# One 128x128 matmul on zeros behind the four raw matmuls of a tile of x

## The chip, the cores and the metric

The kernel runs on all 8 NeuronCores of one Trainium2 chip, cores 0 to 3 on one die and 4 to 7 on the other. Every core runs the same program on its own 256 prompt rows and 4 sample rows, and no core waits for another. The metric is the device time of the slowest core, in microseconds (us). TensorE (PE) has two halves in the profile, the matmuls (PE) and the weight loads (PEld). The other engines are VectorE (DVE), ScalarE (ACT), GpSimd (POOL) and SyncE (SP), whose queue issues all DMAs.

## What is computed

One decoder layer over a hidden width of 1024, in float32. Only the first projection matters for the change; the rest is shortened.

```python
def decoder_layer(x, pos0, pool_buf, conv_buf, short_buf, g_mix_pre, ...):
    h = rms_norm(x, g_mix_pre)                 # x * rsqrt(mean(x^2) + eps) * g
    z = h @ w_in                               # 1024 -> 2048, feeds four mixers
    y_a, nb_pool = pool_mixer(z[..., :gw], ...)
    y_b, nb_conv = conformer_conv(z[..., gw:3 * gw], ...)   # p * sigmoid(gate), conv of 31 taps
    y_c, v_rows = chunk_spatial_gating(z[..., 3 * gw:5 * gw], ...)
    y_d, nb_short = short_gated_conv(z[..., 5 * gw:], ...)
    o = jnp.concatenate([y_a, y_b, y_c, y_d], axis=-1) @ w_out
    x = x + rms_norm(o, g_mix_post)
    f = rms_norm(x, g_ffn_pre)
    f = jnp.square(jax.nn.relu(f @ w_up)) @ w_down
    return x + rms_norm(f, g_ffn_post), ...
```

## The kernel before

Channels lie on the 128 partitions and token rows in the free dimension. x comes as `K` = 8 tiles of 128 channels by `NX` = 290 columns (30 rows of history, 256 prompt rows, 4 sample rows). The weights come as chunks of 1024 x 128: 16 for the input projection, 8 for the output projection, 32 up and 32 down. Nearly all of them are split on the chip into two float32r parts, `w_hi` (ScalarE, line 445, function `hi`) and `w_lo` (VectorE or GpSimd, line 275, function `make_lo`), and multiplied in three matmuls per tile (lines 851 to 853). The first four chunks (`NATIVE` = 4: two for `gate`, two for `p`) are not split. They are multiplied "raw", in plain float32, straight from the landed data: `raw_chunk(c)[:, k, :]` by `y[:, k, :]`, where `y` (in the profile `y_mix`) is tile k of x times the norm's gain, made by VectorE at line 617 and announced by `xg_ready`. The four results grow in four PSUM banks over k = 0 to 7. That double loop at line 918 is the part that the change touches.

The order on each engine is the order in which the code is written; there is no scheduler. TensorE's program begins with 13 matmuls of 128x128 on a constant tile (`keep_warm`, line 900), then runs the double loop. Inside it stand two small pieces: at k = 6 before chunk 3 three matmuls of one column each (`mean_square`, line 884), which sum the squares of x, and at k = 7 before chunk 1 three matmuls of 128, 128 and 34 columns (`spread`, line 893), which copy the root into the bank `side[1]`. ScalarE takes it from there as `r_bc`. After the loop come the split chunks 4 to 15 with the mixers' small matmuls between them, the output projection, the up projection and the down projection.

The last matmul of each raw chunk counts up `chunk_done`. Two things wait for it: VectorE, which evacuates the four banks (lines 628 and 634), and SyncE. A pair of chunks is one DMA of 1 MB, and the landing space has four slots, the first two of which are the room of the raw chunks inside `first_sb`. So SyncE stops at pair 4, the third of these DMAs, with

```python
                if p == NRAW:
                    sp.wait_ge(chunk_done, NATIVE)
```

(lines 299 and 300) until the raw loop is through, and everything later in its queue stands behind that: pair 4, four small tables of the gating mixer, pair 5 and so on. Later pairs wait for the `w_lo` of the chunks whose slot they take (line 303).

`v_sb` is a small buffer of the gating mixer, `[128, 3, 256]`. GpSimd clears its last third at line 344, which raises `pool_init` to 6.

Of the kernel before, what the change touches and what calls it, by code (L numbers as in the profile page):

```python
# [22 lines left out]
P = 128  # L23
# [11 lines left out]
NCH = NPR // P  # L35
# [23 lines left out]
NATIVE = 4  # L59
# [5 lines left out]
TAPS_LEAD = 2  # L65
WARM = (13, 2, 6)
EARLY_UP = 6
Y_STEPS = [slice(0, 2), slice(2, 4), slice(4, 6), slice(6, 7), slice(7, 8)]
NBLK = 3
STAT, VAR = 300, 320  # L70
# [12 lines left out]
def build_program():  # L83
    nc = bass.Bass("TRN2", target_bir_lowering=False)
    PE, DVE, SC, GP = nc.tensor, nc.vector, nc.scalar, nc.gpsimd
# [23 lines left out]
    def sb(name, shape, dt=F32, to=es):  # L109
        return to.enter_context(nc.sbuf_tensor(name, shape, dt))  # L110

    def sem(name):
        return es.enter_context(nc.semaphore(name))
# [34 lines left out]
    v_sb, v_n = sb("v_sb", [P, NCH + 1, GW], to=p1), sb("v_n", [P, NCH + 1, GW], to=p1)  # L148
# [17 lines left out]
    side = [es.enter_context(nc.psum_tensor(f"side{i}", [P, 512], F32)) for i in range(2)]  # L166
# [7 lines left out]
    pool_init, sguw_causal = sem("pool_init"), sem("sguw_causal")  # L174
# [52 lines left out]
    def psum(name, i):  # L227
        return bank[OUT[name, i] % NBANK]
# [16 lines left out]
    def raw_chunk(c):  # L245
        slot, half = (c // 2) % NRAW, c % 2
        if slot < NATIVE // 2:
            return first_sb[:, :, NX + (2 * slot + half) * P:NX + (2 * slot + half + 1) * P]
        return raw[:, slot - NATIVE // 2, :, half * P:(half + 1) * P]
# [36 lines left out]
    with es, nc.Block() as block:  # L286

        @block.sync
        def _(sp):
# [8 lines left out]
            for p in range(NATIVE // 2 + 1, NCHUNK // 2):  # L298
# [19 lines left out]
                if p == UP0 // 2 + 2:  # L318
# [8 lines left out]
                    sp.dma_start(chunkv_d, gamma[:, :]).then_inc(small_out, 16)  # L327
            for i, rows in enumerate(Y_STEPS):
                sp.wait_ge(y_ready, i + 1)
                sp.dma_start(y_d[:, rows, :], xsq[:, rows, 0:NTK]).then_inc(y_out, 16)  # L330
            sp.wait_ge(small_out, 16 * 7)
            sp.wait_ge(y_out, 16 * len(Y_STEPS))

# [103 lines left out]
        def _(act):  # L437
            def hi(c):

                if c >= NCHUNK:  # L440
                    return
                wait_raw(act, c)
                if c >= NATIVE + NSLOT:
                    act.wait_ge(chunk_done, c - NSLOT + 1)
                SC.activation(w_hi[:, c % NSLOT, :, :], raw_chunk(c), ACT.Copy).then_inc(hi_ready, 1)  # L445
# [91 lines left out]
            for m in range(K):  # L537
                act.wait_ge(chunk_done, OUT0 + m + 1)
                SC.activation(y[:, m, 0:NTK], psum("o", m)[:, 0:NTK], ACT.Square).then_inc(o_squared, 1)
                if m < EARLY_UP:  # L540
                    hi(UP0 + m)
# [7 lines left out]
            SC.activation(root[:, :], side[0][:, STAT:STAT + NBLK], ACT.Sqrt, bias=eps[:, :]).then_inc(x1_root, 1)  # L549
            for c in range(UP0 + EARLY_UP, UP0 + NSLOT - 1):  # L550
                hi(c)
# [25 lines left out]
        def _(dve):  # L577
            def lo(c):

                if c >= NCHUNK:  # L580
                    return
                wait_hi(dve, c)
                make_lo(DVE, c).then_inc(lo_ready, 1)
# [181 lines left out]
            for m in range(K):  # L765
                dve.wait_ge(o_squared, m + 1)
                DVE.tensor_scalar(xsq[:, m, 0:NTK], psum("o", m)[:, 0:NTK], col("mix_post", m), None, op0=ALU.mult)\
                    .then_inc(o_gained, 1)
                if 0 < m <= EARLY_UP:
                    lo(UP0 + m - 1)  # L770
# [33 lines left out]
            DVE.reciprocal(root[:, :], root[:, :]).then_inc(x1_r, 1)  # L804
            for c in range(UP0 + EARLY_UP, UP0 + NSLOT):
                lo(c)
# [29 lines left out]

            for i in range(len(Y_STEPS) + 1):
                if i < len(Y_STEPS):
                    rows = Y_STEPS[i]
                    DVE.tensor_tensor(xsq[:, rows, 0:NTK], xsq[:, rows, 0:NTK],  # L840
                                      over_tiles(side[1][:, 0:NTK], rows.stop - rows.start), op=ALU.mult).then_inc(f_scaled, 1)
                if i > 0:
                    rows = Y_STEPS[i - 1]
                    dve.wait_ge(f_scaled, i)
# [4 lines left out]
        def _(pe):  # L849
# [22 lines left out]
            def in_projection(c, name, t, n0):  # L872
                pe.wait_ge(*lo_turn(c))
                wait_bank(pe, name, t)
                weight_chunk(c, psum(name, t)[:, 0:NX - n0], xg_hi[:, :, n0:NX], xg_lo[:, :, n0:NX])

            def mean_square(squares, first, done=None):

                for b, (block, _) in enumerate(blocks(squares.shape[1])):
                    mm = PE.matmul(side[0][:, STAT + b:STAT + b + 1], squares[:, block], rms_ones[:, 0:1],  # L884
                                   start=first and b == 0, stop=done is not None and b == NBLK - 1)
                if done is not None:
                    mm.then_inc(done, 1)

            def spread(n, root_inv, done):

                pe.wait_ge(root_inv, 1)
                for b, (_, new) in enumerate(blocks(n)):
                    mm = PE.matmul(side[1][:, new], root[:, b:b + 1].broadcast_to([P, P]), ident[:, P - (new.stop - new.start):P],  # L893
                                   start=True, stop=True)
                mm.then_inc(done, 1)

            def keep_warm(n, to=side[0]):

                for _ in range(n):
                    PE.matmul(to[:, 0:P], rms_ones[:, :], rms_ones[:, :], start=True, stop=True)  # L900
# [2 lines left out]
            pe.wait_ge(pool_init, 2)  # L903
            keep_warm(WARM[0])

            for k in range(K):
                pe.wait_ge(xg_ready, k + 1)
                for c in range(NATIVE):
                    if k == 0 and c == T:
                        pe.wait_ge(second_in, 16)  # L910
                    if k == K - 2 and c == NATIVE - 1:
                        pe.wait_ge(x_sum, K - 1)
                        mean_square(sq_sum[:, :], True, x_ms)
                    if k == K - 1 and c == 1:
                        pe.wait_ge(pool_init, 8)
                        spread(NX, x_r, x_spread)
                    out = psum("gate", c) if c < T else psum("p", c - T)
                    last = PE.matmul(out[:, 0:NX], raw_chunk(c)[:, k, :], y[:, k, :], start=(k == 0), stop=(k == K - 1))  # L918
                    if k == K - 1:
                        last.then_inc(chunk_done, 1)  # L920
            for t in range(T):
                in_projection(4 + t, "v", t, HC)
            for t in range(T):
# [4 lines left out]
            for i in range(NCH + 1):  # L928
                n = P if i < NCH else NSM
                wait_bank(pe, "rows", i)  # L930
                for t in range(T):
                    last = PE.matmul(psum("rows", i)[0:n, t * P:(t + 1) * P], v_rows[:, t, i * P:i * P + n], centre[:, :],
                                     start=True, stop=True)
# [18 lines left out]
            for t in range(T):  # L952
                wait_bank(pe, "gating", t)
                out = psum("gating", t)
                for h in range(2):
                    a, hd = h * HEAD, 2 * t + h
                    w = slice(hd * HEAD, (hd + 1) * HEAD)
                    for i in range(NCH):
                        PE.matmul(out[a:a + HEAD, i * P:(i + 1) * P], v_n[:, i, w], sguw[:, hd, :], start=True, stop=True)
                    last = PE.matmul(out[a:a + HEAD, NPR:NTK], v_n[0:NSM, NCH, w], sguw[0:NSM, hd, 0:NSM],  # L960
                                     start=True, stop=True)
# [84 lines left out]
            for k in range(K):  # L1046
                pe.wait_ge(x1_hi, k + 1)
                for i in range(FIRST_UP):
                    for w in (w_hi, w_lo):
                        PE.matmul(psum("up", i)[:, 0:NTK], w[:, (UP0 + i) % NSLOT, k, :], xg_hi[:, k, HC:NX],  # L1050
                                  start=k == 0 and w is w_hi, stop=False)
                pe.wait_ge(x1_lo, k + 1)
                for i in range(FIRST_UP):
                    last = PE.matmul(psum("up", i)[:, 0:NTK], w_hi[:, (UP0 + i) % NSLOT, k, :], xg_lo[:, k, HC:NX],
                                     start=False, stop=k == K - 1)
# [8 lines left out]
            for m in range(K):  # L1064
                wait_bank(pe, "f", m)
                for q in range(Q):
                    c = DN0 + Q * m + q
# [93 lines left out]
```

## Time and profile before

| what | us |
|---|---|
| time before, median of 2 runs | 311.12 (310.52 to 311.73) |
| the profiled execution, its own time | 311.44 |
| its span on the slowest core, core 1 | 309.9 |
| spans of the other cores | 303.2 to 309.6 |
| TensorE matmul busy, core 1 | 287.2 (93%) |
| VectorE, ScalarE, GpSimd busy, core 1 | 174.9, 149.2, 76.9 |

The span runs from the first to the last instruction of a core; the remaining 1.5 us of the profiled execution lie around it. Rows of the trace give times from the start of the span. A float32 matmul stands in the trace as two records, so that the 32 raw matmuls are 64 records. Records of TensorE overlap each other, since one is drained while the next one streams; what a matmul costs in a stream is therefore read from the distance between starts, and not from its duration.

### The profile page before, as it was taken

Reading aid. Unit: us, or ns where it says so; the run is one execution under the profiler, and the core shown is the slowest. Engines: PE = TensorE matmul, PEld = TensorE weight load, DVE = VectorE, ACT = ScalarE, POOL = GpSimd, SP = SyncE. Lnnn points to the kernel's source line nnn. Section 1 sums busy time; section 2 is a strip of 40 time slices with the busy share of each in tenths; the row PEclk is TensorE's granted clock in tenths of the full one; section 3 lists DMA queues with packets and bytes.
Section 4 is the critical chain, followed back from the end, with each engine's and each line's share of the span. In section 5 each row is a group of like instructions: output and inputs, shape, how many; then the busy total and the mean of one; then the engine's idle time right before and its main releaser. Section 6 shows DMA issues by size and latency. Waiting matters only on the chain.

```text
span 309.9 us, 6431 instructions; the slowest of 8 cores (303.2 to 309.9 us)
## 1 busy us (share of the span) xinstructions
PE 287.2 (93%) x2274; PEld 280.5 (91%) x2274; DVE 174.9 (56%) x304; ACT 149.2 (48%) x260; POOL 76.9 (25%) x71
## 2 busy tenths in 40 slices
PE   8999995998997999999999999999999999999930
PEld 8789995998996989999999999999999999999930
DVE  0557927965559792898666666664344445420051
ACT  2456359553386353898556556554443443320010
POOL 2348797599968050000000000000000000000000
PEclk9999999999999799999999999999999999999975
DMA  6997997134567860399754754757546452000017
GB/s 141 282 277 155 299 315 242 42 135 137 158 128 90 240 217 2 137 250 288 237 179 139 228 177 141 227 180 258 151 169 232 142 188 87 0 2 0 2 38 100
DMA packets 31518, 49.68 MB, mean 160 GB/s; under 512 B 3576, under 2 KB 27648, under 8 KB 28800
## 3 DMA queue, kind: packets, MB, share of 16 engines
q1 hardware_dynamic: 31488, 49.28, 54.1%
q8 instruction: 19, 0.31, 0.4%
q14 instruction: 11, 0.09, 0.1%
HBM read 48.11 MB, written 1.17 MB: 159 GB/s over the span
## 4 chain that ended last, share of the span: by engine, by line
PE 74%; issue 6%; DVE 6%; DMA 4%; POOL 3%; ACT 2%; SPq 1%; DVEq 0%; ACTq 0%; POOLq 0%
PE bank L851 21%; PE bank L853 21%; PE bank L852 21%; PE bank L918 5%; DMA raw<-w 4%; PE side L900 2%; POOL sq_sum L425 2%; PE side L884 1%; PE side L893 1%; DVE side L596 1%; DVE xg_lo L778 1%; ACT v_n L486 1%; DVE xsq L840 1%; POOL w_lo L275 1%; DVE first_sb L788 1%
## 5 line engine op out<-in xcount | busy, mean ns | idle before, releaser
L851 PE MATMUL bank<-xg_hi,w_hi 128*128 128x260 f32 (+2 forms) x328 | 94.0, 286 | 3.7 <-ACT v_n L486 3.7
L853 PE MATMUL bank<-xg_hi,w_lo 128*128 128x260 f32 (+2 forms) x328 | 93.4, 285 | 0.0
L852 PE MATMUL bank<-xg_lo,w_hi 128*128 128x260 f32 (+2 forms) x328 | 93.0, 284 | 0.0
L853 PE MATMUL bank<-u_hi,w_lo 128*128 128x260 f32 x256 | 72.3, 283 | 0.0
L851 PE MATMUL bank<-u_hi,w_hi 128*128 128x260 f32 x256 | 72.3, 282 | 0.0
L852 PE MATMUL bank<-u_lo,w_hi 128*128 128x260 f32 x256 | 72.1, 282 | 0.0
L851 PEld LDWEIGHTS bank<-xg_hi,w_hi 128*128 128x128 f32 x328 | 62.1, 189 | 4.2 <-issue 4.1
L852 PEld LDWEIGHTS bank<-xg_lo,w_hi 128*128 128x128 f32 x328 | 62.2, 190 | 0.1
L853 PEld LDWEIGHTS bank<-xg_hi,w_lo 128*128 128x128 f32 x328 | 61.9, 189 | 0.0
L445 ACT ACTIVATE w_hi<-raw 128x1024 fp32r<-128x1024 f32 x44 | 46.2, 1053 | 22.2 <-PE bank L853 19.8
L445 ACT ACTIVATE w_hi<-first_sb 128x1024 fp32r<-128x1024 f32 x40 | 41.8, 1055 | 26.8 <-PE bank L853 19.1
L275 DVE TENSOR_TENSOR w_lo<-raw,w_hi 128x1024 fp32r<-128x1024 f32 x33 | 40.5, 1227 | 17.0 <-ACT w_hi L445 16.8
L851 PEld LDWEIGHTS bank<-u_hi,w_hi 128*128 128x128 f32 x256 | 48.2, 188 | 0.0
L853 PEld LDWEIGHTS bank<-u_hi,w_lo 128*128 128x128 f32 x256 | 48.1, 188 | 0.0
L852 PEld LDWEIGHTS bank<-u_lo,w_hi 128*128 128x128 f32 x256 | 48.1, 188 | 0.0
L275 DVE TENSOR_TENSOR w_lo<-first_sb,w_hi 128x1024 fp32r<-128x1024 f32 x32 | 39.5, 1236 | 14.4 <-ACT w_hi L445 14.4
L275 POOL TENSOR_TENSOR w_lo<-raw,w_hi 128x1024 fp32r<-128x1024 f32 x11 | 26.2, 2397 | 5.8 <-ACT w_hi L445 5.6
L559 ACT ACTIVATE square_u<-relu_u 128x260 f32<-128x260 f32 x32 | 13.5, 423 | 28.3 <-DVE relu_u L821 27.3
L821 DVE SCALAR_TENSOR_TENSOR relu_u<-bank,r_bc 128x260 f32<-128x260 f32 x32 | 13.5, 425 | 20.8 <-PE bank L853 20.8
L596 DVE SCALAR_TENSOR_TENSOR side<-g_ext,first_sb,side 128x256 f32<-128x256 f32 x58 | 24.3, 482 | 0.2
L851 PE MATMUL bank<-y_hi,w_hi 128*128 128x260 f32 x64 | 18.6, 290 | 1.1 <-DVE y_lo L742 1.1
L275 POOL TENSOR_TENSOR w_lo<-first_sb,w_hi 128x1024 fp32r<-128x1024 f32 x8 | 17.5, 2194 | 3.0 <-ACT w_hi L445 3.0
(152 smaller groups left out, 349.8 us busy)
## 6 DMA issues: line engine op xcount, KB each, us to landing
raw<-w SPq DMA_DIRECT2D x21, 1024.0 KB, 6.6
first_sb<-w SPq DMA_DIRECT2D x20, 1024.0 KB, 7.5
first_sb<-first SPq DMA_DIRECT2D x7, 401.0 KB, 9.5
raw<-w SPq DMA_DIRECT2D x2, 512.0 KB, 13.1
y<-xsq SPq DMA_DIRECT2D x3, 260.0 KB, 5.3
first_sb<-first SPq DMA_DIRECT2D x1, 328.0 KB, 3.5
y<-xsq SPq DMA_DIRECT2D x2, 130.0 KB, 6.2
sguw_sb<-sguw SPq DMA_DIRECT2D x1, 256.0 KB
```

Of the source, the lines that this page charges most:

```text
L275: return eng.tensor_tensor(w_lo[:, c % NSLOT, :, :], raw_chunk(c), w_hi[:, c % NSLOT, :, :].bitcast(F32), op=ALU.subtract)
L425: GP.tensor_tensor(sq_sum[:, 0:NTK], y[:, 0, 0:NTK] if m == 1 else sq_sum[:, 0:NTK], y[:, m, 0:NTK], op=ALU.add)\
L445: SC.activation(w_hi[:, c % NSLOT, :, :], raw_chunk(c), ACT.Copy).then_inc(hi_ready, 1)
L486: SC.activation(v_n[n, i, w], psum("rows", i)[n, w], ACT.Copy, scale=v_root[n, 4 * i + h:4 * i + h + 1])\
L559: SC.activation(square_u[:, i % 2, :], relu_u[:, i % 2, :], ACT.Square).then_inc(u_squared, 1)
L596: DVE.scalar_tensor_tensor(out=out, in0=g_ext[:, t, k:k + NPR], scalar=col("conv_w", t * CONV_W + k), in1=side[t][:, 0:NPR], op0=ALU.mult, ...
L821: DVE.scalar_tensor_tensor(out=relu_u[:, i % 2, :], in0=psum("up", i)[:, 0:NTK], scalar=0.0, in1=r2_bc[:, 0:NTK], op0=ALU.max, op1=ALU.mul ...
L851: PE.matmul(out, a_hi, b_hi, start=first, stop=False)
L852: PE.matmul(out, a_hi, b_lo, start=False, stop=False)
L853: return PE.matmul(out, a_lo, b_hi, start=False, stop=last)
L900: PE.matmul(to[:, 0:P], rms_ones[:, :], rms_ones[:, :], start=True, stop=True)
L918: last = PE.matmul(out[:, 0:NX], raw_chunk(c)[:, k, :], y[:, k, :], start=(k == 0), stop=(k == K - 1))
```

## The change

Inside the raw loop TensorE gets one more matmul behind the fourth chunk (c = 3) of a tile: 128x128, float32, both operands from the cleared third of `v_sb`, result into `side[1]`, which is written again in full by `spread` before anyone reads it. It stands in the `elif` of the test for the last tile, so it is there for k = 0 to 6 and not for k = 7: seven matmuls in all. Ahead of the loop TensorE waits for `pool_init` 6, the clearing of `v_sb`. No other engine's program changes.

```diff
@@ -65,6 +65,7 @@
+REST_AFTER = (NATIVE - 1,)
@@ -903,6 +904,7 @@
             pe.wait_ge(pool_init, 2)
             keep_warm(WARM[0])
 
+            pe.wait_ge(pool_init, 6)
             for k in range(K):
                 pe.wait_ge(xg_ready, k + 1)
                 for c in range(NATIVE):
@@ -918,6 +920,8 @@
                     last = PE.matmul(out[:, 0:NX], raw_chunk(c)[:, k, :], y[:, k, :], start=(k == 0), stop=(k == K - 1))
                     if k == K - 1:
                         last.then_inc(chunk_done, 1)
+                    elif c in REST_AFTER:
+                        PE.matmul(side[1][:, 0:P], v_sb[:, NCH, 0:P], v_sb[:, NCH, P:2 * P], start=True, stop=True)
```

TensorE's program from its start to the end of the raw loop, before. L900 are the warm-up matmuls, L918 the raw ones, L884 `mean_square` and L893 `spread`:

```order
L900 MATMUL side<-rms_ones 128x128 x13
L918 MATMUL bank<-y_mix,first_sb 128x290 x27
L884 MATMUL side<-rms_ones,sq_sum 128x1 x3
L918 MATMUL bank<-y_mix,first_sb 128x290 x2
L893 MATMUL side<-ident,root 128x128 x2
L893 MATMUL side<-ident,root 128x34
L918 MATMUL bank<-y_mix,first_sb 128x290 x3
```

The same stretch of TensorE's program after the change, where L920 are the raw matmuls, L924 the new one, L885 `mean_square` and L894 `spread`; the rows left out repeat the pair of L920 x4 and L924 for k = 1 to 5:

```order
L901 MATMUL side<-rms_ones 128x128 x13
L920 MATMUL bank<-y_mix,first_sb 128x290 x4
L924 MATMUL side<-v_sb 128x128
...
L920 MATMUL bank<-y_mix,first_sb 128x290 x3
L885 MATMUL side<-rms_ones,sq_sum 128x1 x3
L920 MATMUL bank<-y_mix,first_sb 128x290
L924 MATMUL side<-v_sb 128x128
L920 MATMUL bank<-y_mix,first_sb 128x290
L894 MATMUL side<-ident,root 128x128 x2
L894 MATMUL side<-ident,root 128x34
L920 MATMUL bank<-y_mix,first_sb 128x290 x3
```

Six of the seven stand ahead of `mean_square`, the seventh stands between it and `spread`, and nothing else has moved.

## Rows read from the trace of the kernel before

**Rows 1.** The page: busy time, and TensorE's granted clock and DMA in 40 slices

```profile
PE 287.2 (93%) x2274; PEld 280.5 (91%) x2274; DVE 174.9 (56%) x304; ACT 149.2 (48%) x260; POOL 76.9 (25%) x71
...
PEclk9999999999999799999999999999999999999975
DMA  6997997134567860399754754757546452000017
```

**Rows 2.** Timeline of TensorE's matmuls: start, us, what, records, idle before

```profile
1.46 5.89 PE L900 MATMUL side<-rms_ones 128*128 128x128 f32 x26 [1.46 <-POOL head_mean L338]
7.14 13.51 PE L918 MATMUL bank<-y_mix,first_sb 128*128 128x290 f32 x54
```

**Rows 3.** Chain that ended last, in order of time: start us, us, what

```profile
7.34 13.30 PE bank L918 x54
20.64 0.56 PE side L884 x6
21.21 1.09 PE bank L918 x4
22.30 0.59 PE side L893 x6
22.89 1.56 PE bank L918 x6
24.52 0.55 SPq L304
...
28.07 0.55 SPq L304
28.77 13.90 DMA raw<-w
...
43.78 1.04 ACT w_hi L445
44.82 0.80 ACT v_sb L478 x3
...
49.19 2.46 ACT v_n L486 x12
```

**Rows 4.** Timeline of the weight loads (PEld), around the two small pieces

```profile
20.24 0.88 PEld L884 LDWEIGHTS side<-rms_ones,sq_sum 128*128 128x128 f32 x6
...
21.96 0.81 PEld L893 LDWEIGHTS side<-ident,root 128*128 128x128 f32 x6
```

**Rows 5.** Instructions on tile side: duration ns min/median/max

```profile
L900 PE MATMUL side<-rms_ones x26: 421/421/553, 1.5 to 6.9; 128*128 128x128 f32 x26
...
L893 PE MATMUL side<-ident,root x6: 197/275/278, 22.1 to 22.6; 128*128 128x128 f32 x4, 128*128 128x34 f32 x2
```

**Rows 6.** Timeline of DVE: the gained tiles 1 to 3 of x

```profile
8.22 0.37 DVE L617 TENSOR_SCALAR y_mix<-first_sb 128x290 f32<-128x290 f32 x1 [3.15 <-DMA first_sb<-first]
...
10.50 0.37 DVE L617 TENSOR_SCALAR y_mix<-first_sb 128x290 f32<-128x290 f32 x1 [1.54 <-DMA first_sb<-first]
...
11.42 0.37 DVE L617 TENSOR_SCALAR y_mix<-first_sb 128x290 f32<-128x290 f32 x1 [0.19 <-DMA first_sb<-first]
```

**Rows 7.** Waits of TensorE on core 6: us in total, times, longest

```profile
PE bank L851 <- ACT v_n L486: 3.6, 1, 3.6
...
PE bank L918 <- DVE y_mix L617: 1.0, 1, 1.0
```

**Rows 8.** Waits of the DMA queue (SP), whole span

```profile
SPq L300 <- PE bank L918: 4.0, 1, 4.0
```

**Rows 9.** Windows, core 1: busy of each engine, granted clock, DMA share, GB/s

```profile
22.00:24.00 2.00, 2.00 (x13) 1.75 (x12) 0.43 (x2) 1.51 (x3) 1.34 (x1) 1.00 0.62 158
24.00:26.00 2.00, 2.00 (x17) 1.92 (x16) 1.01 (x3) 1.99 (x5) 1.65 (x2) 1.00 0.33 79
...
30.00:35.00 5.00, 5.00 (x43) 5.00 (x43) 5.00 (x15) 2.01 (x2) 2.68 (x2) 1.00 0.97 264
...
130.00:200.00 70.00, 70.00 (x580) 70.00 (x579) 50.35 (x81) 45.62 (x82) 0.00 (x0) 1.00 0.64 198
```

**Rows 10.** Windows 100 to 110 of core 1, then 100 to 110 of core 3

```profile
100.00:110.00 10.00, 8.85 (x58) 8.42 (x58) 7.74 (x16) 3.34 (x9) 2.44 (x4) 0.83 0.92 245
...
100.00:110.00 10.00, 9.95 (x58) 9.71 (x59) 6.52 (x14) 3.34 (x9) 1.96 (x3) 0.69 0.96 269
```

**Rows 11.** Spans and mean granted clock of cores 1, 4 and 6

```profile
core 1: 309.9 us, clock 0.975
...
core 4: 303.2 us, clock 0.981
...
core 6: 307.5 us, clock 0.969
```

## The prediction

> **What bounds the kernel now.** I began with the list of cores, since the slowest one sets the time: core 1, 309.9 us, while core 4 needs 303.2 [rows 11]. The busy times put TensorE first by far, 93% of core 1's span against 56% for VectorE [rows 1]. That is an average, so the question is what sets the pace in the stretch that the change touches, from about 7 to 24 us.
>
> There the timeline of TensorE has 54 records of the raw matmuls in 13.51 us, in one piece, with no idle time noted before them [rows 2]. In the chain that ended last the same piece is 13.30 us, that is 0.246 us a record and 0.49 us a raw matmul [rows 3]. TensorE reaches tile 1 at 7.34 + 8 x 0.246 = 9.31, tile 2 at 11.28 and tile 3 at 13.25. VectorE has those tiles ready at 8.22 + 0.37 = 8.59, at 10.87 and at 11.79 [rows 6]. The smallest slack is 0.41 us, so on core 1 the loop never waits for x. TensorE itself is the bound of this stage.
>
> What hangs on its end? The chain goes on from the last raw matmul, at 24.45, to the DMA queue at 24.52, to the issue at 28.07 and to a load that lands at about 42.7; then to ScalarE's split, the squares of v and the scaling of v [rows 3]. The queue had waited 4.0 us for just that matmul [rows 8], and the DMA engines had nearly run dry meanwhile: 0.62 and 0.33 busy from 22 to 26 us, but 0.97 at 30 to 35 [rows 9]. So the weight stream of the mixers starts with the end of the raw loop and is then limited by itself. VectorE's side (banks, gate, taps) hangs on the same matmuls. From 130 us on TensorE is busy for all of its 70 us window [rows 9] and gives nothing back. I find no stretch that would make up for a late end of the raw loop.
>
> **The change, step by step.** Seven float32 matmuls of 128x128 are added, and a wait.
>
> The wait for the cleared buffer costs nothing: TensorE comes to it after the warm-up, at about 7.1 us [rows 2], and it asks only for one more of the short clears that GpSimd makes one behind the other; TensorE's own first wait, for the second of them, ended at 1.46 [rows 2]. Were GpSimd five microseconds late, the wait would bite; nothing points there.
>
> The price of one such matmul in a stream. *By columns*: a 290-column raw matmul takes 2 x 13.30 / 54 = 0.493 us, so 128 columns are 0.493 x 128 / 290 = 0.217. *From below*: the three matmuls of one column took 0.56 us together [rows 3], 0.187 each, though they stream almost nothing. Each brings its own 128x128 weights, and that load is the floor. *From the side*: `spread` is three matmuls, two of exactly the new shape and one of 34 columns, in 0.59 us [rows 3], 0.197 each; if the narrow one cost the floor of 0.187, the wide ones cost 0.20. *From above*: the weight loads of `spread` cover 0.81 us [rows 4], 0.27 a matmul. I take 0.22, near the value by columns, since that shape streams and loads for nearly the same time and one of the two is always a little late. Seven are 7 x 0.22 = 1.54 us, with bounds of 7 x 0.187 = 1.31 and 7 x 0.27 = 1.89. A bound far above that is the price at the lower clock. The warm-up matmuls have this shape too, and 26 records took 5.89 us [rows 2], 0.45 a matmul; their duration of 421 ns against 275 for the same shape in `spread` [rows 5] says that they ran at 1.2 GHz and the later ones at 2.4. (The first slices of the clock row read 9 all the same [rows 1]; there the durations are the better witness.) Seven at that price would be 3.2 us.
>
> What lies on the path. On core 1 all seven: the slack of each tile only grows when TensorE comes later. On core 6 TensorE waited 1.0 us once for a tile of x [rows 7]; the matmul that stands directly ahead of that wait lies in it, which leaves six, 1.32 us. The six that stand ahead of `mean_square` delay the sum of squares, the root and so `r_bc` by 1.32 us; the seventh is in the time in which ScalarE and VectorE make the root. All of VectorE's evacuations start 1.3 to 1.5 us later, and the DMA queue is released 1.54 us later. I cost the landing of pairs 4 and 5 and of what follows at the same shift, because the DMA engines idle before it today. The result goes into `side[1]`, which is rewritten by `spread` in order on the same engine, so no wait is added there. Two records per matmul make 14 more records, 2288 in all.
>
> Sum on the profiled execution: 311.44 + 1.54 = 312.98. The median before is 0.32 lower than that execution, so 311.12 + 1.54 = 312.66, and I say **312.7 us**, 0.5% slower. A measurement of this kernel can tell about 2% (6.2 us) from no change, and this lies well inside.
>
> **A rule that speaks for the change.** The granted clock is at 1.00 in the windows of the stage [rows 9], and 0.246 us a record holds from tile 0 to tile 6 without a change of pace [rows 3]. So in this run nothing limited TensorE there and zeros can't relieve anything. The Trainium skill, page "TensorE: Matmul & The Clock Gate", section Part 1, describes a peak-current limiter that takes a whole die to 13/16 of the clock once three of its cores run dense matmuls, and says that all-zero operands don't trip it. By that rule all eight cores would be limited before and seven resting matmuls could win something back; by the rows the term is nought. The trace has no such level here.
>
> **The rivals.**
>
> *A, hidden by late tiles.* If the input comes later on the slowest core, more of the seven fall into waits for x. For: core 6 already waits 1.0 us [rows 7], and the slack of tile 2 on core 1 is only 0.41. Against: from tile 3 on the slack is 1.46 us and grows. With three of seven hidden, 4 x 0.22 = 0.88 and 312.0 us.
>
> *B, relief.* The zeros lower the load, and a stretch of lower clock that stands in the trace today goes away. There is one on the way from the output projection to the up projection: 0.83 in the window 100 to 110 on core 1 and 0.69 on core 3 [rows 10]. A half-rate share of 0.17 in 10 us is 3.4 us at 1.2 GHz and costs at most 1.7 us. Then 312.7 - 1.7 = 311.0. Against: that stretch lies 80 us behind the zeros and right behind waits of TensorE. What the time would be if the current rule were at work is the same kind of gain, out of the raw loop itself, and the rows leave it no size.
>
> *C, one more stretch at half clock.* The waits in the middle shift against the stretches of lower clock. Core 6 waited 3.6 us for the scaled v [rows 7], nearly what core 1 did, and has the lower mean clock, 0.969 against 0.975 [rows 11]. If the slowest core gets one such stretch more, of the size of core 1's, it is 312.7 + 1.7 = 314.4.
>
> *D, over 2% slower.* Matmuls on zeros between the raw ones let the clock fall to 1.2 GHz inside the raw loop. The loop is 17.1 us long (7.34 to 24.45), and each microsecond of it at half clock becomes two, so at worst 311.1 + 17.1 + 3.2 = 331.4. It decides over 2% from the point where more than 4.7 us of the loop's work (6.2 - 1.5) runs at half rate. Against: TensorE is never idle in the loop, and the clock rose to its upper level during, or right after, 5.9 us of matmuls of this very shape [rows 2, 5], so this shape keeps it up; and the new ones are 7 x 0.22 = 1.5 of 18.7 us. For: those had a constant other than zero, and no row shows zeros.
>
> **How the numbers follow.** Forecast 0.73, A 0.11, B 0.06, C 0.08, D 0.02. The range has to hold the forecast with its price bounds (1.31 to 1.89), the scatter of the runs before (310.52 to 311.73) and A: from 310.52 + 0.88 = 311.4 at the low end, which I widen to 311.1 so that it takes in most of B, up to 311.73 + 1.89 = 313.6, widened to 314.5 for C. Outside are D, the rest of B and some scatter of C, together under 2 in 10. Chances: faster by over 2% 0.01, within 2% 0.96, slower by over 2% 0.03, which is D and a little for two of C's stretches together with something unseen.
>
> **What the changed kernel's profile would show.** If I am right: no idle time of TensorE in the raw loop of the slowest core; the distance from the fourth raw matmul of a tile to the first of the next grows by 0.22 us; the raw loop ends at 25.9 to 26.1 us; the queue's wait for it grows from 4.0 to about 5.5; pair 4 is issued at about 26.1; later pieces of the chain are all some 1.5 us later, and the down projection has the same length. Wrong in price: the distance grows by 0.19 or 0.27. A would show as waits for the gained tile in the raw loop, B and C as a changed number of stretches with a clock under 1.00 between 40 and 110 us, D as raw records twice as far apart. What would make the forecast wrong altogether is a slack in the weight stream after 24 us that I don't see: then the loop ends 1.5 us later, and the load that ends at 42.7 lands at the same time as before.

## The result, and the profile after

The changed kernel takes 311.96 us in the median of 34 executions (310.73 the lowest), the kernel before 311.1 in the median of 33 (310.08 the lowest). The ratio is 1.0028 with a 95% interval of 1.0018 to 1.0038, so the change costs 0.87 us (0.56 to 1.18). It is slower, as forecast, and by less than the 1.54 us of the sum. On the chips that the experiments further down ran on, groups of cores spent part of the span at a granted clock of 0.81, in the kernel before as in all others, so the whole-chip times there are not compared with these, and the experiments are read on the cores that kept their clock.

TensorE's timeline on core 4, the slowest core of the changed kernel, is in the same form as [rows 2]:

```profile
1.44 5.75 PE L901 MATMUL side<-rms_ones 128*128 128x128 f32 x26 [1.44 <-POOL head_mean L339]
7.03 2.12 PE L920 MATMUL bank<-y_mix,first_sb 128*128 128x290 f32 x8
8.98 0.38 PE L924 MATMUL side<-v_sb 128*128 128x128 f32 x2
9.20 2.12 PE L920 MATMUL bank<-y_mix,first_sb 128*128 128x290 f32 x8
...
21.55 0.72 PE L885 MATMUL side<-rms_ones,sq_sum 128*128 128x1 f32 x6
...
25.34 0.50 PE L852 MATMUL bank<-xg_hi,w_hi 128*128 128x260 f32 x1
```

The distance from the matmul on zeros to the next raw one is 9.20 - 8.98 = 0.22 us, the price that the prediction took, and a tile now takes 9.20 - 7.03 = 2.17 us. There is no bracket of idle time on any raw matmul. The loop, from its first raw matmul to the first split one, is 25.34 - 7.03 = 18.31 us. On core 3 it was 16.78 before (7.12 to 23.90) without a wait, so seven cost 1.53, 0.22 each:

```profile
7.12 13.37 PE L918 MATMUL bank<-y_mix,first_sb 128*128 128x290 f32 x54
...
23.90 0.50 PE L851 MATMUL bank<-xg_hi,w_hi 128*128 128x260 f32 x1
```

The chain that ended last, same core, in the form of [rows 3]:

```profile
24.18 1.56 PE bank L920 x6
25.81 0.55 SPq L305
...
29.88 0.55 SPq L305
30.59 13.01 DMA raw<-w
...
44.70 1.04 ACT w_hi L446
45.74 0.80 ACT v_sb L479 x3
```

The order of links is the same. The loop ends at 25.74 (24.45 before), pair 4 is issued at 25.81 (24.52), the load of pair 5 is through at 43.60 (42.67) and ScalarE's split comes at 44.70 (43.78). These are two cores of two executions, so the difference between a shift of 1.29 us at the issue and one of 0.93 at the end of the load can't be told from scatter here. The queue's waits and the windows answer to [rows 8, 9]:

```profile
SPq L301 <- PE bank L920: 5.4, 1, 5.4
```

```profile
24.00:26.00 2.00, 2.00 (x13) 1.68 (x12) 0.83 (x2) 1.70 (x3) 2.00 (x1) 1.00 0.04 8
26.00:28.00 2.00, 2.00 (x19) 2.00 (x18) 1.26 (x4) 1.99 (x5) 0.75 (x3) 1.00 0.00 0
...
100.00:110.00 10.00, 8.17 (x43) 8.20 (x44) 7.12 (x14) 2.42 (x7) 2.23 (x3) 0.66 0.96 266
130.00:200.00 70.00, 70.00 (x581) 70.00 (x580) 50.87 (x83) 45.74 (x82) 0.00 (x0) 1.00 0.63 198
```

The queue waits 1.4 us longer, and the DMA engines stand still from 24 to 28 us, where they were 0.33 busy at 24 to 26 before. The down projection is untouched. One thing is new on the slowest core, a stretch at 1.2 GHz from 51.3 to 54.7 us. The window of 50 to 60 us on core 1 before, and on core 4 after (the third value from the right is the granted clock):

```profile
50.00:60.00 10.00, 9.76 (x82) 9.65 (x83) 7.95 (x25) 7.22 (x17) 4.69 (x4) 1.00 0.37 129
```

```profile
50.00:60.00 10.00, 8.83 (x59) 8.86 (x60) 7.94 (x25) 7.73 (x20) 6.29 (x4) 0.83 0.50 180
```

One of eight cores had such a stretch before (core 6), and three after (0, 3 and 4). The single execution's spans show how little one of them can say about 1 us:

```profile
core 3: 308.9 us, clock 0.970
core 4: 309.1 us, clock 0.969
core 5: 307.2 us, clock 0.974
```

The slowest span is shorter than before (309.1 against 309.9) though the median time is longer. The cores differ among themselves by 3.5 us here (305.6 to 309.1) and 6.7 us before [rows 11], and the loop begins anywhere from 5.8 to 7.1 us: it began at 6.05 where the clock rose at 4.9, and at 7.1 where it rose at 7.1 to 7.6.

### The profile page after: what moved, and what is told of

Same layout as the page of the kernel before. It is cut to its first block, busy times and chain, and to the rows that moved or that the text cites. A ratio compares the mean times of both kernels' runs of the same rounds, so it can differ in the third digit from the quotient of the medians.

```text
span 309.1 us, 6460 instructions; the slowest of 8 cores (305.6 to 309.1 us)
## 1 busy us (share of the span) xinstructions
PE 290.6 (94%) x2288; PEld 284.7 (92%) x2288; DVE 176.4 (57%) x304; ACT 149.1 (48%) x260; POOL 76.6 (25%) x71
## 4 chain that ended last, share of the span: by engine, by line
PE 82%; DMA 4%; issue 4%; DVE 3%; POOL 2%; SPq 1%; ACT 1%; DVEq 0%; ACTq 0%; POOLq 0%
PE bank L852 23%; PE bank L854 23%; PE bank L853 22%; PE bank L920 5%; DMA raw<-w 4%; POOL sq_sum L426 2%; PE side L901 2%; PE side L885 1%; PE side L894 1%; DVE xg_lo L779 1%; DVE xsq L841 1%; PE bank L963 1%; DVE first_sb L789 1%; SPq L317 1%; DVE xsq L784 1%
## 5 line engine op out<-in xcount | busy, mean ns | idle before, releaser
L852 PEld LDWEIGHTS bank<-xg_hi,w_hi 128*128 128x128 f32 x328 | 62.8, 191 | 3.8 <-issue 3.8
L853 PEld LDWEIGHTS bank<-xg_lo,w_hi 128*128 128x128 f32 x328 | 62.9, 192 | 0.1
L854 PEld LDWEIGHTS bank<-xg_hi,w_lo 128*128 128x128 f32 x328 | 62.6, 191 | 0.0
```

Of the source, the lines that this page charges most:

```text
L852: PE.matmul(out, a_hi, b_hi, start=first, stop=False)
L853: PE.matmul(out, a_hi, b_lo, start=False, stop=False)
L854: return PE.matmul(out, a_lo, b_hi, start=False, stop=last)
```

## The experiments

Three theories. **A**: the seven cost what they take, less what lies in waits for tile 1. **B**: a delay of the raw loop is partly absorbed by the weight stream behind it. **C**: zeros relieve the chip and give something back. "Full-clock cores" are those whose mean granted clock over an execution was above 0.958. Their mean span, taken over all executions, is compared with that of the kernel before on the same chip (one chip for e1 to e4, a second for e5 to e8, a third for e9 to e12); the error is one standard error, and it is a little too small, since the cores of one execution are not independent.

| kernel | whole-chip ratio (95%) | full-clock cores: mean span, number | before, same chip |
|---|---|---|---|
| e1, four per tile | 1.0241 (1.0131 to 1.035) | 310.52, 16 | 305.85, 44 |
| e2, seven late | 0.9946 (0.9829 to 1.0063) | 307.53, 32 | 305.85, 44 |
| e3, seven on data | 1.0167 (1.0022 to 1.0312) | 307.83, 16 | 305.85, 44 |
| e4, seven in the down projection | 1.0117 (1.0029 to 1.0204) | 307.35, 24 | 305.85, 44 |
| e5, the change again | 1.0212 (1.0172 to 1.0253) | 306.80, 22 | 305.92, 14 |
| e6, seven late again | 1.0124 (1.0021 to 1.0227) | 307.48, 10 | 305.92, 14 |
| e7, four per tile again | 1.0337 (1.03 to 1.0374) | 311.37, 32 | 305.92, 14 |
| e8, tables early | 1.0042 (0.9978 to 1.0105) | 306.25, 6 | 305.92, 14 |
| e9, the change a third time | none | 308.21, 22 | 305.84, 34 |
| e10, seven late a third time | 1.0029 (0.9875 to 1.0183) | 307.33, 29 | 305.84, 34 |
| e11, tables early and 10 warm-ups | none | 303.77, 20 | 305.84, 34 |
| e12, rests in both places | none | 312.46, 18 | 305.84, 34 |

A second reading comes from the timelines of the profiled executions, on the cores that were not at 0.81 in their first 60 us. Means and standard errors, in us. The loop is taken to end where the first split matmul starts, as in the 18.31 above; "to the norm" is the piece from there to `mean_square` behind the output projection, which began at 100.92 on core 1 before:

| raw loop | cores | starts | length | ends | to the norm |
|---|---|---|---|---|---|
| as before (before, e4) | 10 | 6.71 | 17.17 ± 0.13 | 23.88 | 75.57 ± 0.38 |
| the change (after, e5, e9) | 20 | 6.53 | 18.53 ± 0.05 | 25.06 | 75.66 ± 0.27 |
| seven late (e2, e10) | 10 | 6.54 | 18.62 ± 0.10 | 25.16 | 75.48 ± 0.43 |
| four per tile (e1, e7) | 16 | 6.54 | 23.06 ± 0.02 | 29.61 | 75.18 ± 0.36 |
| as before, 10 warm-ups, tables early (e11) | 6 | 5.66 | 17.91 ± 0.17 | 23.58 | 73.09 ± 0.48 |

The means mix cores that waited for tile 1 with cores that did not (4 of 10 waited in the first row, 3 of 20 in the second, none of 16 in the fourth). The shortest loops, those without a wait, say it without scatter: 16.76 us before, 18.31 with seven and 23.01 with 28, which is 0.22 a matmul both times.

**e1 and e7: four per tile.**

```diff
-REST_AFTER = (NATIVE - 1,)
+REST_AFTER = (0, 1, 2, 3)
```

> Four matmuls on zeros per tile instead of one, 28 in all, for k = 0 to 6; at the 0.22 us that the trace shows for one they are 6.2 us of TensorE. The seven of the change are 1.5 us by that price and moved the time by 0.87 (0.56 to 1.18), so 0.67 us went somewhere. Theory A (waits for the first tiles of x cover a part that doesn't grow much): 5.5 to 6.0 us over before. Theory B (what comes later, the weight stream, absorbs a fixed share of any delay): 0.57 of 6.2, 3.5 us over before. Theory C (zeros relieve the chip and speed something else up): at most like B, and less than four times 0.87.

> 28 matmuls on zeros, four per tile. Each costs 0.22 in the raw loop of the trace, four of them can lie in the wait for tile 1. Theory A: 5.4 to 6.2 over before. Theory B, a fixed share of any delay is absorbed later: 3.5. On the cores with a full clock of the first run of it I read 4.7 with an error of 0.6, between the two.

One tile of e1 on core 3, in TensorE's timeline:

```profile
6.63 0.65 PE L920 MATMUL bank<-y_mix,first_sb 128*128 128x290 f32 x2
7.12 0.38 PE L924 MATMUL side<-v_sb 128*128 128x128 f32 x2
7.34 0.65 PE L920 MATMUL bank<-y_mix,first_sb 128*128 128x290 f32 x2
7.83 0.38 PE L924 MATMUL side<-v_sb 128*128 128x128 f32 x2
```

Each costs 0.22 again (7.12 to 7.34). The loop is 5.89 us longer than before in the mean, against 28 x 0.22 = 6.2, and the full-clock cores together take 5.2 ± 0.5 us more (4.7 in e1, 5.4 in e7). That is just under theory A's 5.4 to 6.2, within the error, and three errors above the 3.5 of B.

**e2, e6 and e10: all seven late.**

```diff
-                    elif c in REST_AFTER:
-                        PE.matmul(side[1][:, 0:P], ...)
+                    elif c in REST_AFTER and k == K - 2:
+                        for _ in range(K - 1):
+                            PE.matmul(side[1][:, 0:P], ...)
```

> The same seven matmuls on zeros, but all seven behind the last raw matmul of tile k = 6, where no tile of x is waited for any more. Theory A (part of the seven lies in waits for tiles 1 and 2): nothing is hidden, the full 1.5 us over before. Theory B (absorbed later, in the weight stream): again 0.87, since the end of the raw loop moves as before. Theory C (relief by zeros): again about 0.87.

> All seven on zeros behind the last raw matmul of tile 6, as before, beside the changed kernel. Theory A (a part of the seven lies in the wait for tile 1): up to 0.22 us more than the changed kernel. Theory B: the same as the changed kernel within 0.1. If both are near 1.5 over before, the 0.87 was a low reading.

> Seven on zeros behind tile 6. Theory A: no wait for tile 1 is behind them, so 0.1 to 0.3 over the changed kernel, 1.5 over before. Theory B: equal to the changed kernel.

TensorE's timeline of e2 on core 3:

```profile
6.25 13.36 PE L920 MATMUL bank<-y_mix,first_sb 128*128 128x290 f32 x54
...
20.60 1.72 PE L925 MATMUL side<-v_sb 128*128 128x128 f32 x14
22.16 0.65 PE L920 MATMUL bank<-y_mix,first_sb 128*128 128x290 f32 x2
```

Seven in a row are 22.16 - 20.60 = 1.56 us, 0.223 each, the best single reading of the price. The loop is 1.45 longer than before, and the full-clock cores take 1.7, 1.6 and 1.5 us more. All three are the full price, as A has it. Against the changed kernel the loop differs by 0.09, inside the errors, so the part that a wait for tile 1 hides is at most one matmul, as counted. The times can't show that part: against the change on the same chip seven late take 0.7 ± 0.7 more in e6 (306.80 in e5) and 0.9 ± 0.4 less in e10 (308.21 in e9), where A had 0.1 to 0.3 more.

**e3: seven on data.** The operands are tile k and its raw weights; the product is thrown away.

```diff
-                        PE.matmul(side[1][:, 0:P], v_sb[:, NCH, 0:P], v_sb[:, NCH, P:2 * P], start=True, stop=True)
+                        PE.matmul(side[1][:, 0:P], raw_chunk(c)[:, k, :], y[:, k, HC:HC + P], start=True, stop=True)
```

> The seven matmuls in the places of the change, but on data: 128 columns of the gained tile by the raw weights instead of zeros, with the result thrown away as before. Theories A and B, in which the operands don't matter: 0.87 over before. Theory C (zeros relieve the chip, which gives back 0.67): 1.5 us or more over before.

TensorE's timeline on core 2:

```profile
8.10 0.39 PE L924 MATMUL side<-y_mix,first_sb 128*128 128x128 f32 x2
8.67 2.19 PE L920 MATMUL bank<-y_mix,first_sb 128*128 128x290 f32 x8 [0.18 <-DVE y_mix L618]
10.70 0.38 PE L924 MATMUL side<-y_mix,first_sb 128*128 128x128 f32 x2
10.91 2.46 PE L920 MATMUL bank<-y_mix,first_sb 128*128 128x290 f32 x8
13.20 0.44 PE L924 MATMUL side<-y_mix,first_sb 128*128 128x128 f32 x2
13.47 2.56 PE L920 MATMUL bank<-y_mix,first_sb 128*128 128x290 f32 x8
15.85 0.44 PE L924 MATMUL side<-y_mix,first_sb 128*128 128x128 f32 x2
```

Data cost the same 0.21 to 0.22 (10.70 to 10.91). The first line also shows how the wait for tile 1 covers a matmul: the next raw one starts 0.57 later and not 0.22. The third raw group takes 2.29 us (10.91 to 13.20) and the fourth 2.38 (13.47 to 15.85), where 1.95 is usual (7.03 to 8.98 above): this core fell to a lower clock inside the loop, of which more below. The full-clock cores take 2.0 ± 0.5 more than before. That is more than the 0.87 of A and B and agrees with C's 1.5, but it agrees as well with a price of 1.54 for either operand, and the 16 cores can't tell 1.5 from 2.0. Inconclusive for the 0.67 us.

**e4: seven in the down projection**, one behind each of the first seven output tiles, on a constant. The kernel holds seven; its expectation speaks of 28 by a slip of mine, and 7 x 0.22 = 1.54 is what it should have said.

```diff
                     weight_chunk(c, psum("f", m)[:, 0:NTK], u_hi, u_lo, q * K, q == 0, q == Q - 1)
+                if m < K - 1:
+                    PE.matmul(side[1][:, 0:P], rms_ones[:, :], rms_ones[:, :], start=True, stop=True)
```

> The kernel before with seven 128x128 matmuls on a constant in the down projection, one behind each chunk-of-four's first seven chunks of output, that is four per output tile for seven tiles, 28 in all, where TensorE streams without a gap and nothing waits for data. All theories of the raw loop say nothing here: it measures the price at the device time, 28 x 0.22 = 6.2 us. If it is clearly less, the price of one in a stream is less than its distance in the trace, and the missing 0.67 us is no loss at all but a wrong price.

The full-clock cores take 1.5 ± 0.5 us more, the same as for seven in the raw loop. There nothing can hide them, so the price holds at the device time as well.

**e5 and e9: the change again.**

> The changed kernel itself, beside the others of this group on one chip. If the 0.87 us is the true value, 0.6 to 1.2 over before here as well. In addition, from the four kernels before: on that chip cores showed a granted clock of 0.81 from 11 to 14 us on, inside the raw loop, where the seven matmuls were late, on data, or absent from the loop, and on none of the cores with four on zeros per tile. Theory C in its new form (the zeros hold off this lower clock inside the loop): on a chip that shows it, the change has fewer such cores in the loop than before has, and its time is at or below before.

> The changed kernel once more, beside two others. Over all traces so far the piece from the end of the raw loop to the start of the up projection has one length whatever the loop did (48 cores, slope 0.99 with an error of 0.08), so theory B (absorbed later) is as good as gone. The loop itself is longer by 1.34 in the mean of the cores, since one of the seven lies in a wait for tile 1 on cores that start early. Theory A: 1.1 to 1.6 over before. If 0.87 was no low reading: 0.6 to 1.1.

The full-clock cores take 0.9 more in e5 and 2.4 in e9, the latter above what either reading had; taken together 307.5 against 305.86, 1.6 ± 0.3. The loop is 1.36 ± 0.14 longer. The last column of the second table speaks against B: over the 56 cores of its first four rows the start of the norm follows the end of the loop with a slope of 0.98 ± 0.08. That slope rests on the loops with four per tile. They end 5.7 us later, of which B would absorb 2.5, and the piece behind them is shorter by 0.4 ± 0.5. For the shift of the change itself, 1.2 us, the piece differs by +0.1 ± 0.5, which alone could not tell B's 0.5 from nothing. The weight stream gives nothing back that these traces can show.

The part on the clock came out in a way that no theory had. Windows of e9, core 2, and then of e4, core 0, whose raw loop is that of the kernel before (in each line the third value from the right is the granted clock, and behind it stand the DMA share and GB/s):

```profile
14.00:25.00 11.00, 11.00 (x58) 9.05 (x57) 5.12 (x9) 4.98 (x10) 4.10 (x5) 1.00 0.92 235
...
112.00:120.00 8.00, 7.52 (x57) 7.34 (x56) 3.50 (x6) 2.63 (x8) 3.15 (x4) 0.84 0.01 3
120.00:270.00 150.00, 150.00 (x1127) 150.00 (x1126) 84.60 (x118) 76.82 (x125) 0.00 (x0) 0.81 0.53 175
270.00:280.00 10.00, 10.00 (x82) 10.00 (x81) 4.17 (x5) 4.39 (x6) 0.00 (x0) 0.91 0.04 14
```

```profile
10.00:15.00 5.00, 5.00 (x20) 3.82 (x19) 3.36 (x8) 2.71 (x8) 2.37 (x4) 0.88 0.95 288
15.00:25.00 10.00, 10.00 (x41) 7.84 (x41) 4.63 (x8) 4.13 (x9) 3.10 (x5) 0.81 0.81 229
110.00:170.00 60.00, 59.70 (x445) 59.25 (x444) 41.41 (x65) 36.24 (x69) 5.27 (x7) 0.81 0.53 167
170.00:180.00 10.00, 10.00 (x82) 10.00 (x82) 6.25 (x11) 5.05 (x9) 0.00 (x0) 0.93 0.57 191
180.00:280.00 100.00, 100.00 (x836) 100.00 (x835) 52.42 (x64) 47.81 (x69) 0.00 (x0) 1.00 0.48 160
```

One core keeps its full clock in the loop and falls to 0.81 at the up projection until past 270 us. The other falls at about 12 us and is back before 180. In the twelve profiles, the cores at 0.81 inside the raw loop were 26 of 40 where the loop held no zeros before tile 6 (e2, e4, e6, e8, e10), 6 of 8 with data in the change's places (e3), 8 of 24 with the change's zeros (e5, e9, e12), and 0 of 16 with four zeros per tile; in e11, without zeros and with a shorter warm-up, 2 of 8. They always fell in pairs, so these are half as many independent cases. Four zeros per tile clearly hold that level off inside the loop (0 of 8 pairs against 14 of 24 without zeros before tile 6), and zeros behind tile 6 or matmuls on data don't. For the change itself, 4 of 12 pairs, the profiles leave it open.

The timed executions settle it. In the profiles of all kernels but e1, e7 and e12 a core at 0.81 from the loop on took 315.5 to 320.1 us, and one at 0.81 from the up projection on 320.8 to 324.6, so the span tells the two apart. With the cut at 320.3, on the two chips of e5 and e9: the kernel before fell in the loop on 63 of 112 pairs (56%), the one with seven late on 45 of 84 (54%), the change on 16 of 56 (29%, with a standard error of 6%). On the chip of e3 the matmuls on data stand at 35 of 48 beside 72 of 116 before. With four per tile every slower pair took 325.4 us or more, as those that fell late in the profiles, so none of 56 fell in the loop. One matmul on zeros per tile halves the falls inside the loop, and four end them.

It gains nothing: of the pairs that passed the loop, 18 of 40 under the change were slow at the longer span, 25 of 49 before and 20 of 39 with seven late. So a pair that the zeros spare in the loop falls later about as often as any other, and that fall costs more, as e9's own cores show:

```profile
core 0: 308.1 us, clock 0.972
...
core 2: 324.6 us, clock 0.886
...
core 6: 319.0 us, clock 0.889
```

Core 2 fell at 113 us and takes 16.5 us more than core 0; core 6 fell in the loop and takes 10.9 more. One such pair sets the time of the chip, and 12 of 14 executions of the change had one, against 17 of 28 before. That is the likely reason for the longer times with the change in e5 (median 326.58 against 320.56) and e9 (326.76 against 324.64), and no run isolates it. The expectation that the time would be at or below before on such a chip is refuted in e5.

**e8: the four small tables ahead of the queue's wait.** The loop is that of the kernel before.

```diff
                     sp.dma_start(wpool[:, :, :], wpool_d).then_inc(mixer_in, 16)
+                    sp.dma_start(sguw[:, :, :], sguw_d).then_inc(gating_in, 16)
+                    sp.dma_start(sgub[:, :, :], sgub_d).then_inc(gating_in, 16)
+                    sp.dma_start(beta[:, :], beta_d).then_inc(gating_in, 16)
+                    sp.dma_start(gamma[:, :], gamma_d).then_inc(gating_in, 16)
-                if p == 4:
-                    ... (the same four)
```

> The kernel before with the four small tables of the gating mixer issued ahead of the queue's wait for the raw loop, and not between pairs 4 and 5. It asks what the end of the raw loop is worth through the weight stream: pair 5 is then issued some 3 us earlier (25 instead of 28). If the stream behind the loop is the limit (the prediction's step, theory A), the stall of TensorE for the scaled v shrinks and the time falls by 0.5 to 2 us. If it has slack that absorbs a part of a delay (theory B), the time does not move.

Only two cores of its profile kept their clock; on them the stall for the scaled v was 0.5 and 0.8 us (mean of the eight cores before 2.3), and the piece to the norm 73.8. The times say nothing: 1.0042 with an interval across 1, and six full-clock cores. Inconclusive by itself, so the edit went into e11.

**e11: tables early and 10 warm-up matmuls**, on the kernel before. It has e8's edit and this one:

```diff
-WARM = (13, 2, 6)
+WARM = (10, 2, 6)
```

> The kernel before with the four small tables ahead of the queue's wait, and 10 warm-up matmuls instead of 13, without the change. The raw loop then starts at 5.7 and not up to 7.1, and tile 1 (ready at 8.1 to 9.2) sets its pace on every core: its end comes 0 to 0.4 earlier. Pair 5 is issued 3 us earlier. Theory A, which says that the stream behind the loop is the limit: the stall for the scaled v shrinks from a mean of 2.6 to 1 to 2 us; together 0.5 to 2 us under before. Theory B: nothing moves but the 0 to 0.4.

The DMA queue's timeline on core 5, and then the windows of that core:

```profile
21.63 0.41 SPq L315 DMA_DIRECT2D gamma_sb<-gamma  x1
23.86 1.49 SPq L304 DMA_DIRECT2D first_sb<-w  x2
25.51 1.75 SPq L304 DMA_DIRECT2D raw<-w  x1
```

```profile
26.00:28.00 2.00, 2.00 (x19) 2.00 (x18) 1.79 (x5) 1.97 (x3) 1.98 (x1) 1.00 1.04 339
30.00:35.00 5.00, 5.00 (x44) 5.00 (x43) 5.00 (x14) 3.29 (x4) 4.46 (x4) 1.00 1.06 292
```

Pairs 4 and 5 are issued one behind the other from 23.86, and the DMA engines are full at 26 to 28 us, where the changed kernel's stand still. The mean stall for the scaled v falls to 0.5 us on the six cores that were at full clock there, the piece to the norm from 75.57 to 73.09, and the full-clock cores take 303.77 against 305.84, 2.1 ± 0.6 us less. With e8, whose two cores show the same shorter piece with 13 warm-ups, this says that the stream behind the loop is the limit of that stretch, as the prediction's chain had it. It is the only kernel here with a better reading than both, on these cores; the whole-chip medians, 323.59 and 324.64, had too few comparable executions for a ratio. A win at the 311 us level is suggested and not shown.

**e12: rests in both places.** The changed kernel with 24 more matmuls on the identity in the up projection.

```diff
                         PE.matmul(psum("up", i)[:, 0:NTK], w[:, (UP0 + i) % NSLOT, k, :], xg_hi[:, k, HC:NX],
                                   start=k == 0 and w is w_hi, stop=False)
+                    PE.matmul(side[0][:, 0:P], ident[:, :], ident[:, :], start=True, stop=True)
```

> The changed kernel with 24 more 128x128 matmuls, on the identity, between the 72 matmuls of the first three up chunks. Traces so far show a granted clock of 0.81 for about 160 us, from 11 to 14 us inside the raw loop or, where that did not happen, from 112 us on, some 5 us after the clock went back to 1.00 for the up projection. Theory C in its new form (resting matmuls hold that level off, and the change only moves it from 11 to 112 us): with rests in both places fewer cores show it at all, and on a chip that shows it the time is up to 10 us under the changed kernel's. Theories A and B: 24 x 0.22 = 5.3 us over the changed kernel less its waits in that stretch, so 3 to 5.

Four of its cores fell in the loop, and none of the other four fell at the up projection. Its four timed executions agree: seven of 16 pairs were slow, all at 323.6 to 324.8 us, the span of the early falls in its profile (324.0 to 324.7), and none of the other nine fell, where 8 of 19 did under the change on the same chip. Nine pairs make that likely and no more. On the full-clock cores it costs 6.6 ± 0.4 us over before and 4.3 ± 0.4 over the change on the same chip (308.21), inside the 3 to 5 of A and B. Its whole-chip median, 325.96, is 0.8 under the change's in e9 (326.76), not 10.

## Why the prediction was right in its direction and too high in its sum

*TensorE is the bound of the loop and never waits on the slowest core.* Right: no idle bracket in its loop. The added wait for `pool_init` cost nothing, though it asks for four more counts than TensorE's first wait and not for one more clear, as the prediction had it: GpSimd's clearing of `v_sb` ended at 2.4 us on core 4, and the loop began at 7.03.

*The price, 0.22 a matmul.* Right: 0.22 in the loop, for zeros and for data, and 0.223 in a row of seven. The value by columns, 0.217, was nearer than either bound (0.187 and 0.27).

*All seven on the path, or six on cores that wait for tile 1.* Right in kind. In the mean of the cores the loop grew by 1.36 and not by 1.56, which the error of 0.14 hardly tells apart. Tile 1 is the only one waited for, so rival A could never hide three of seven, since only one stands ahead of that wait; I should have bounded it so. That A's number, 312.0, is the measured one is a coincidence.

*The queue's wait 4.0 to 5.5, pair 4 issued at 26.1.* 5.4 and 25.81. The loop ended at 25.74 and not at 25.9 to 26.1: it began 0.11 earlier, and on core 1 before, the clock had risen only after the loop's first records.

*The weight stream passes the whole shift on.* Supported: slope 0.98 ± 0.08 between the loop's end and the norm, the same stall for the scaled v before and after (2.3 us in the mean of eight cores), and the gain of e11. For the 1.5 us of the change alone it is carried over from the 6 us of e1 and e7.

*The sum, 1.54.* The mis-sized term. Measured on the whole chip: 0.87 (0.56 to 1.18). Up to 0.2 is the matmul that lies in the wait for tile 1, which I counted for core 6 and did not carry into the sum; the slowest cores of the two profiles, core 1 before and core 4 after, had no such wait. With it the sum is 1.34, and 0.2 to 0.8 us are left without a cause, without it up to 1.0. Theory B is refuted at the size it would need, and C has nothing to relieve where the clock was at 1.00 throughout the loop. The full-clock cores of the other chips say 1.6 ± 0.3 for the same change. The slowest of eight cores may move by less than the mean, because the stall and the lower-clock stretches scatter by more than 1 us from core to core (the piece from loop to norm ran from 73.4 to 78.3). My estimate from the full-clock spans on record: eight drawn at a time from the 92 of before have a slowest of 308.2 in the mean, and from the 44 of the change 309.5. That is 1.3 ± 0.3, no longer clearly apart from 0.87, but the guess itself gives only 0.3 of it, and drawn cores are no real executions. It stays open.

*Rivals B and C.* The stretch of lower clock around 100 us was there on every core, before and after, and none went away, so B's sign is absent. C's sign is there: the slowest core has one stretch more than core 1 had, the one from 51.3 us, and its window of 100 to 110 us is at 0.66, where core 1 had 0.83 [rows 10] and core 3 0.69. C's price is not: the span of the profiled execution is 309.1 and not 1.7 us longer than 309.9. The same stretch stood on 2 of 10 cores with the raw loop of before, on 9 of 20 under the change, on 6 of 10 with seven late and on 4 of 16 with four per tile, which orders by no theory here. What it costs was not measured.

*The rule weighed in the prediction.* The traces of the 311 us runs have no level between 1.2 and 2.4 GHz in the loop; on the experiments' chips there is one, 0.81. The Trainium skill, page "TensorE: Matmul & The Clock Gate", section Part 1, gives a limit of 13/16, which is 0.81, with dense matmuls on three cores of a die, and says that zero operands don't trip it. The level and the part on zeros agree with the counts above, where zeros in part of the stream hold it off in part. Two things differ: cores fell in pairs and not as whole dies (core 2 and 3 of e9, and not 0 and 1), and the level ended after about 160 us while TensorE was still fully busy, where the page has it hold as long as the load does. I had given the rule no size in time; here it was 11 to 16 us, and the zeros moved it to the dearer place.

## What to carry to other kernels

A filler matmul between dense ones costs its place in the stream, here 0.22 us for 128 columns of float32, whatever it multiplies. Only one that stands directly ahead of a wait is free, as far as the wait covers it, so count those and no others. If filler is meant to keep a clock limit away, look at where the limit falls instead: here it cost 16.5 us from the up projection on, which is bound by TensorE, and 10.9 us from the raw loop on, with waits for loads behind it.

## What the runs showed of the hardware

A granted clock of 0.81 began on pairs of cores (0 and 1, 2 and 3, 4 and 5, 6 and 7), at 10.4 to 14.6 us in the raw loop or at 109 to 117 us in the up projection. In both cases it lasted about 160 us, with a 1.2 GHz stretch around 108 us inside it on most cores of the early case. A raw group of eight records took 2.38 us at that level and 1.95 at full clock, 1.22 times as long.
